# Row sums of the squares of tiles 0 to 6: from the middle of a stage's last unit to the wait behind it

**Profiler page.** One profiled execution on the slowest core, in us unless ns is written; L12 is line 12 of the kernel. 1 busy time (PEld: TensorE's weight loads), 2 busy tenths in 40 slices (PEclk: granted clock), 3 DMA queues, 4 the chain that ended last, 5 costly groups with the idle time before them and its releaser, 6 DMA issues.

```text
span 2585.1 us, 32603 instructions
## 1 busy us (share of the span) xinstructions
PE 2501.8 (97%) x12185; PEld 1980.6 (77%) x12185; DVE 1443.0 (56%) x2237; ACT 1123.8 (43%) x1991; POOL 43.6 (2%) x28
## 2 busy tenths in 40 slices
PE   5998999999999899999999999999999999999998
PEld 2886888888776678888887777778877777777887
DVE  6778765556756644433456644554465654455445
ACT  4565434323535534433444534443354554444243
POOL 2000000000000000000000000000010000000001
PEclk7999999999999999999999999999999999999999
DMA  6435466666221113222332122222223122122223
GB/s 234 155 106 186 148 211 202 209 202 211 89 90 56 52 65 107 95 95 96 98 107 73 58 76 68 74 78 89 100 90 103 64 71 66 62 82 72 96 98 106
DMA packets 77901, 280.35 MB, mean 108 GB/s; under 512 B 8640, under 2 KB 8896, under 8 KB 77504
## 3 DMA queue, kind: packets, MB, share of 16 engines
q1 hardware_dynamic: 60624, 218.02, 25.3%
q10 hardware_dynamic: 17136, 60.37, 7.1%
HBM read 276.26 MB, written 2.10 MB: 108 GB/s over the span
## 4 chain that ended last, share of the span: by engine, by line
PE 90%; DVE 6%; ACT 2%; issue 1%; DMA 0%; ACTq 0%; SPq 0%; DVEq 0%
PE ps L220 26%; PE ps L222 25%; PE ps L221 25%; PE ps L1740 2%; PE ps L1827 2%; PE ps L1800 1%; PE ps L1643 1%; PE ps L1744 1%; PE ps L1161 1%; PE ps L1700 1%; DVE wl L215 1%; ACT wh L212 1%; PE ps L511 1%; PE ps L512 1%; PE ps L1924 1%
## 5 line engine op out<-in xcount | busy, mean ns | idle before, releaser
L215 DVE TENSOR_TENSOR wl<-raw,wh 128x1024 fp32r<-128x1024 f32 x374 | 459.1, 1227 | 692.1 <-ACT wh L212 692.1
L220 PE MATMUL ps<-xh,wl 128*128 128x512 f32 x1744 | 698.4, 400 | 9.6 <-DVE wl L215 3.5
L222 PE MATMUL ps<-xh,wh 128*128 128x512 f32 x1744 | 682.2, 391 | 0.0
L221 PE MATMUL ps<-xl,wh 128*128 128x512 f32 x1744 | 681.8, 391 | 0.0
L212 ACT ACTIVATE wh<-raw 128x1024 fp32r<-128x1024 f32 x374 | 394.9, 1056 | 648.2 <-PE ps L222 624.2
L220 PE MATMUL ps<-bh,wl 128*128 128x512 f32 x1158 | 459.4, 397 | 13.2 <-DVE wl L215 7.0
L221 PE MATMUL ps<-bl,wh 128*128 128x512 f32 x1158 | 452.0, 390 | 0.0
L222 PE MATMUL ps<-bh,wh 128*128 128x512 f32 x1158 | 452.0, 390 | 0.0
L220 PEld LDWEIGHTS ps<-xh,wl 128*128 128x128 f32 x1744 | 328.6, 188 | 128.0 <-issue 46.1
L222 PEld LDWEIGHTS ps<-xh,wh 128*128 128x128 f32 x1744 | 328.8, 189 | 70.3
L221 PEld LDWEIGHTS ps<-xl,wh 128*128 128x128 f32 x1744 | 329.0, 189 | 65.9 <-issue 1.4
(11 more groups left out here) (318 smaller groups left out, 2561.8 us busy)
## 6 DMA issues: line engine op xcount, KB each, us to landing
raw<-in_w SPq DMA_DIRECT2D x388, 512.0 KB, 3.3
bA<-in_ada ACTq DMA_DIRECT2D x74, 512.0 KB, 4.6
bC<-in_ada SPq DMA_DIRECT2D x9, 512.0 KB, 10.4
bD<-in_ada ACTq DMA_DIRECT2D x8, 512.0 KB, 4.5
bS<-in_ada ACTq DMA_DIRECT2D x8, 512.0 KB, 4.9
bS<-in_attn_bias ACTq DMA_DIRECT2D x8, 512.0 KB, 3.3
bC<-in_ada ACTq DMA_DIRECT2D x6, 512.0 KB, 4.2
bD<-in_ada SPq DMA_DIRECT2D x5, 512.0 KB, 15.0
```

Source lines behind the costliest of these rows:

```text
L215: e.tensor_tensor(wl[p][:], raw[p][:], wh[p][:].bitcast(F32), ALU.subtract)\
L220: e.matmul(out, wl[p][:, blk, 0:M], xhi, start=start, stop=False)
L221: e.matmul(out, wh[p][:, blk, 0:M], xlo, start=False, stop=False)
L222: return e.matmul(out, wh[p][:, blk, 0:M], xhi, start=False, stop=stop)
```

**Old kernel.**

| what | before |
|---|---|
| median of 3 runs | 2585.05 us (2584.84 to 2587.58) |
| the profiled execution's own time | 2586.92 us |
| its span in the trace | 2585.1 us |
| TensorE busy | 2501.8 us (97%) |
| TensorE's share of the chain that ended last | 90% |
| VectorE busy | 1443.0 us (56%) |
| ScalarE busy | 1123.8 us (43%) |

**Task.**

```python
def rms_norm(x, g):
    xf = x.astype(jnp.float32)
    y = xf * lax.rsqrt(jnp.mean(xf * xf, axis=-1, keepdims=True) + EPS)
    return (y * g.astype(jnp.float32)).astype(x.dtype)
...
        h = h + g1[:, None, :] * y
        hn = modulate(rms_norm(h, norm2_g[layer]), sh2, sc2)
        h = h + g2[:, None, :] * sqrelu_mlp(hn, mlp_w1[layer], mlp_w2[layer])
        if layer == N_A_LAYERS - 1:
            k_pad, v_pad = shared_kv(h, c_act, kv_norm_g, kv_ada_w, kv_ada_b, kv_w, k_norm_g)
```

**Modification.** In all seven stages the sums of tiles 0 to 6 are issued behind the last unit, ahead of what stood there first. In the three stages with unused products, three of the six are left out. The callers' hooks into the last unit go.

```diff
-            def part_sums(s, n, sq):
-
-                def halfway(kt):
-
-                    if pe and kt == KD // 2:
-                        need(f"{s}sp{n - 2}")
-                        done(token_sums(sq(n - 2), 6), s + "part")
-                return halfway
-
...
                 root, part = sm[:, 0:NT], sm[:, NT:2 * NT]
 
                 if pe:
+                    need(f"{s}sp{n - 2}")
+                    done(token_sums(sq(n - 2), 6), s + "part")
                     between[0]()
                 if dve:
                     need(s + "part")
...
-                        if m == KD - 1:
-                            part_sums("M0n", KD, bTk)(kt - 3)
                         mm = mm3(ps[bk][:], p, blk, bh[:, kt, :], bl[:, kt, :], kt == 0, kt == KW - 1)
...
-                    rstd_of(s, KD, D, bTk, (idle_passes(6), idle_passes(4)), lambda: split(U[0] + 1, 0, 0))
+                    rstd_of(s, KD, D, bTk, (idle_passes(3), idle_passes(4)), lambda: split(U[0] + 1, 0, 0))
                     idle_passes(7)()
...
-                    unit_pe(u0, 0, n, [(bk, used, *FULL, (bh, bl))], before=part_sums("M1n", KD, bTk) if n == KD - 1 else None)
+                    unit_pe(u0, 0, n, [(bk, used, *FULL, (bh, bl))])
```

More of the change, by code:

```diff
@@ L966, in mlp @@
                         elif not up:
-                            unit_pe(u0, 0, i, [(bk, used, *FULL, (bh, bl))], before=by_tile(ev) if n == KD else
-                                    part_sums(nxt, KD, bTk) if c == N_FF - 1 and n == 2 * KD - 1 else None)
+                            unit_pe(u0, 0, i, [(bk, used, *FULL, (bh, bl))], before=by_tile(ev) if n == KD else None)
                         def dots():
@@ L2315, in program @@
                             at = Y_AT[kt]
-                            if m == KD - 1:
-                                part_sums(s + "z", KD, zsq)(kt)
                             if m == 0:
@@ L2423, in program @@
                     if m > 1:
-                        unit_pe(u0, 0, m, [(bk, used, *FULL, (xh, xl))],
-                                before=part_sums("L1n", KD, bDk) if l == 0 and m == KD - 1 else None)
+                        unit_pe(u0, 0, m, [(bk, used, *FULL, (xh, xl))])
                     if act:
```

**Outcome.** New time over old: 0.9974, so close to no change.

The kernel takes 2579.05 us (median of 8 runs, 2577.83 to 2581.96) against 2585.05 us before (8 runs). The ratio is 0.9974, with a 95% interval of 0.9964 to 0.9984: 6.0 us less, with the interval from 4.1 to 9.3.

The account below looks back on a forecast made before the run. TensorE bounds each stage to the unit's last product, then tile 7's chain from read to inverse does; gains of 2.5, 1.6 and 0.5 us sum to 4.6 us, giving 2580.4 us, range 2577.2 to 2583.4.

Parts of the forecast that it names:

- The three stages with unused passes: Ends of three stages: moved sums (0.90 us) and half the passes fit before tile 7's sum; 0.85 us each, 2.5 us.
- The two stages with useful products: Behind the unit, TensorE's 0.41 and 0.49 us waits can take the sums if VectorE's chain starts earlier; 1.6 us together.
- The two stages that go on into projections: TensorE has work anyway, so moving gains little; part of one 0.8 us wait for added squares goes; 0.5 us together.
- The strongest way to a slower kernel: Every stage: moved sums delay tile 7's sum, 0.90 us returns, second restart added; 2586.5 us; chance of over 0.2% slower 0.05.
- The restart of about 0.2 us: Within the strongest way to a slower kernel: a second restart of TensorE, about 0.2 us, added seven times.

**Why the prediction was right in its direction, and short by some of its terms.**

The main cause is shown: a row of sums inside a running unit costs TensorE 0.90 us, and behind the unit it fits into time in which TensorE waits anyway. A row of sums is the few products of one column each (eight loads and eight products in the trace) that add up squares over the features; a unit is a run of 24 long products with eight weight blocks. Seven stages end with such a unit, and behind it stand unused products in three, useful products in two and the next projection in two. Before, the sums of tiles 0 to 6 stood between two of the unit's products and 1.36 us passed from the product ahead to the second one behind, where two steps of 0.23 take 0.46. With the change five of the seven stages end 0.94 to 0.96 us earlier. With the sums behind the unit and another row, which waited for nothing, kept inside it, all five ended as before. Moved to the end of the unit but not out of it, they leave the same 1.36 us from product to product.

Why a row costs this is argued from its loads: eight of them take 1.08 us in the change, and each is followed by a product of one column, which seems too short to hide the next load. No run changed the loads without the products. The Trainium skill, page TensorE: Matmul & The Clock Gate, section LDWEIGHTS (loading the stationary operand), has the time of a load follow its columns; by its rule 128 columns take about 107 ns and eight loads 0.85 us, an estimate from that page. The 0.90 us that the row cost here is near it.

**The three stages with unused passes: 2.5 us forecast, 2.83 measured.** The prediction held that sums and three of the six unused passes together leave room for the square of tile 7, whose sum comes last. They do: 0.34 to 0.41 us of wait are left. It took 0.85 us a stage, though it had worked out 0.90 for the row and gave no reason for taking less; measured 0.94. The rival, that leaving out passes gave the gain, fell: with three passes left out and nothing moved no stage ended earlier, and the kernel took 2585.41 us against 2585.59. But the two belong together: with the sums moved and all six passes kept these three stages gain 1.42 us in place of 2.83, since the passes then hold the sum of tile 7 until 0.45 us behind its square.

**The two stages with useful products: 1.6 us forecast, 1.91 measured.** The 0.90 us that TensorE had idled here (0.41 ahead of the sum, 0.49 ahead of the broadcast that ends the norm) took in the row, as forecast. What the prediction feared, that products behind the sums hold up the sum of tile 7, happens here: its loads start 0.61 us behind the square. VectorE hides it, because it reads the sums only behind a weight split (in the change from 1878.86 to 1880.08), and that split moved forward with the unit; the prediction did not name it.

**The two stages that go on into projections: 0.5 us forecast, 1.07 measured.** This term was mis-sized. In one, TensorE has work in any case and the row of sums only changes its place: the square of tile 7 comes 0.96 us earlier, 0.89 of that is paid behind it, and 0.07 us is left, as the prediction said. In the other it expected part of a 0.8 us wait to go, in which TensorE, ready for the sums, stood until the squares were added up. All of it went: 0.82 us of wait, 0.11 by which the row behind a wait took longer (1.05 us in place of 0.94), and 0.07 as in the other stage make its 1.00 us. The first part of the projection needs nothing from these squares, so it runs first, with 0.19 us of wait for its weights, and the two rows of sums then follow each other without a break. The rows are TensorE's, of the kernel before and of the change:

```profile
1940.41 0.39 PE L222 MATMUL ps<-xh,wh 128*128 128x512 f32 x1
1941.62 1.05 PE L412 MATMUL ps<-cst,bD 128*128 128x1 f32 x8 [0.82 <-DVE bD L399]
...
1948.42 1.00 PE L412 MATMUL ps<-cst,bD 128*128 128x1 f32 x8
```

```profile
1940.50 0.50 PE L1914 MATMUL ps<-wl,bh 128*128 128x512 f32 x1 [0.19 <-DVE wl L215]
...
1943.37 1.84 PE L412 MATMUL ps<-cst,bD 128*128 128x1 f32 x16
```

**The total: 2580.4 us forecast, 2579.05 measured.** The stages give 5.81 us in place of 4.6. What the prediction left out is TensorE's clock: in its trace the change loses 2.70 us behind the first stage with useful products and wins 1.43 behind the second. About 1 us of small gains between the stages is a second term it left out, so it is in part luck that the 6.0 us measured lie so close to the 5.81 of the stages. The strongest way to a slower kernel, the 0.90 us coming back in every stage, is seen in one stage of seven. The restart of about 0.2 us that this way counted a second time in each stage is 0.10 by the rows: behind a row of sums the first long product is followed after 0.33 us in place of 0.23.

**What to carry to other kernels.**

Short products that each load new weights break a run of long ones, here by 0.90 us for eight, in the middle of the run as at its end. Look behind the run for a wait of the same engine with room for them, and take out as much filler as they fill, or the filler turns into the delay. Where a change of some us moves work in time, compare the two traces mark by mark rather than by their ends: here the clock behind one single wait was worth 2.6 us, nearly as much as three of the stages together.

**What the runs showed of the hardware.**

TensorE's clock fell behind some short waits and not behind others, and where it fell moved with the kernel. Behind a wait of 1.75 us for weights the products ran on at once at 0.23 us (granted clock 1.00, 2.4 GHz) in the kernel before and at 0.43 us (granted 0.50, 1.2 GHz) in the change, with the same work ahead. In the kernel before it fell behind the second of two such waits in both of its traces; with the row of sums behind the unit and another kept inside it, it fell behind neither in both, and 2.6 us were won. Rows of TensorE behind the first stage with useful products, of the kernel before and of the change:

```profile
1902.01 0.50 PE L220 MATMUL ps<-xh,wl 128*128 128x512 f32 x1 [1.76 <-DVE wl L215]
1902.35 0.40 PE L221 MATMUL ps<-xl,wh 128*128 128x512 f32 x1
1902.59 0.40 PE L222 MATMUL ps<-xh,wh 128*128 128x512 f32 x1
```

```profile
1896.10 0.80 PE L220 MATMUL ps<-xh,wl 128*128 128x512 f32 x1 [1.74 <-DVE wl L215]
1896.69 0.63 PE L221 MATMUL ps<-xl,wh 128*128 128x512 f32 x1
1897.12 0.63 PE L222 MATMUL ps<-xh,wh 128*128 128x512 f32 x1
```

The Trainium skill, page TensorE: Matmul & The Clock Gate, section What's actually happening, calls the slow level the default, from which activity releases the engine. The rows agree as far as they go: the fall stands behind a wait, and in the change the products are back at 0.23 us from 1902.24 on, after running since 1896.10. With three unused passes left out and nothing put in their place, the clock fell behind one of three waits (granted 0.79 over 8 us, 1.2 us lost), so such filler can be worth its place; one trace doesn't show how often.
